# A hybrid retention and attention layer on 8 cores: input tiles laid out as runs of memory, first rows issued by ScalarE, and the rho broadcast moved

## The diff under test

Three things are changed. First, the tensors in HBM are laid out so that each early load, and each half chunk later on, is one unbroken run: before, `x_own`'s first pieces were 2 KB columns out of rows of 8 KB, those of `w_akav` and the halves of a chunk 2 KB out of rows of 4 KB. A whole chunk in turned form is now read as two runs of 256 KB. Second, the loads of `x_own` and of the turned chunk before the core's own are issued by ScalarE's queue, behind the one of `gain`; the weights stay on SyncE's. Third, the broadcast for pair s+1 stands behind P5 and the state of iteration s (for pair s+2 it stood ahead of P3 there), and `scale_a(s + 1, 0)`, both parts of P1's left side and `att_bias` stand at the start of iteration s; some waits change with it.

```diff
--- before.py
+++ after.py
...
@@ -494,20 +494,18 @@
         OUT_UNITS = [(0, 0), (0, 1), (1, 0), (1, 1)]
         STORES = [(t, slice(SEC * c, SEC * (c + 1))) for t, c in OUT_UNITS]
 
+
+        def turned_rows(chunk):
+            return x_turned[ROW_ORDER[chunk], :, :, :].rearrange("h p c -> p h c")
+
         block = ctx.enter_context(nc.Block())
 
         @block.sync
         def _(sp):
             def source(piece):
                 kind, *at = piece
-                if kind == "o":
-                    return x_own
-                if kind in ("x", "h"):
-                    return x_turned[ROW_ORDER[at[0]], :, :]
                 if kind == "n":
                     return x_rows[ROW_ORDER[at[0]], :, :]
-                if BLOCKS[at[0]] == "akav":
-                    return w_akav[at[1], :, :]
                 return w_blocks[[i for i in BLOCKS if i != "akav"].index(BLOCKS[at[0]]), at[1], :, :]
 
             def load_early(i):
@@ -515,8 +513,15 @@
                 if piece == "ident":
                     sp.dma_start(ident, consts[:, C_IDENT:C_IDENT + P]).then_inc(ident_in, 16)
                     return
+                if piece[0] in ("x", "o"):
+
+                    return
+                if piece[1] == AKAV:
+                    raw = w_akav[part[0] // 2, :, :] if part[0] < HALF_KT else w_akav_late
+                else:
+                    raw = source(piece)
                 cols = slice(0, DM) if part is None else tile_cols(piece, part)
-                sp.dma_start(early_home[piece][:, cols], source(piece)[:, cols]).then_inc(early_in[i], 16)
+                sp.dma_start(early_home[piece][:, cols], raw).then_inc(early_in[i], 16)
 
             def load(n):
                 before = [m for m in range(n) if HOME[m] == HOME[n]]
@@ -529,8 +534,14 @@
                             4: (("w", 0, 3), (7,)), 5: (("w", 0, 1), (3,)), 6: (("w", 0, 2), (5,)),
                             7: (("w", 1, 0), (3,)), 8: (("w", 1, 1), (7,))}[HOME[n]]
                     sp.wait_ge(first_lo, FIRST_STEPS.index(kept) + 1)
-                cols = slice(SEC if PIECES[n][0] == "h" else 0, DM)
-                sp.dma_start(piece_home(n)[:, cols], source(PIECES[n])[:, cols]).then_inc(stage_in[HOME[n]], 16)
+                home = piece_home(n)
+                if PIECES[n][0] == "x":
+                    sp.dma_start(home.rearrange("p (h c) -> p h c", h=2),
+                                 turned_rows(PIECES[n][1])).then_inc(stage_in[HOME[n]], 16)
+                elif PIECES[n][0] == "h":
+                    sp.dma_start(home[:, SEC:DM], half(PIECES[n][1], 1)).then_inc(stage_in[HOME[n]], 16)
+                else:
+                    sp.dma_start(home, source(PIECES[n])).then_inc(stage_in[HOME[n]], 16)
 
             def load_t(j):
                 if j == 0:
@@ -551,7 +562,7 @@
                 sp.dma_start(stage[:, N_STAGE, :], source(("n", n))).then_inc(n_in, 16)
 
             def half(chunk, h):
-                return source(("x", chunk))[:, SEC * h:SEC * (h + 1)]
+                return x_turned[ROW_ORDER[chunk], h, :, :]
 
             def load_a1(s):
                 if s == 0:
@@ -753,8 +764,8 @@
                     pe.wait_ge(v_kept, 2)
                 else:
                     pe.wait_ge(a2_scaled, s)
-                if s >= 5:
-                    pe.wait_ge(att_gated, s - 4)
+                if s >= 3:
+                    pe.wait_ge(att_gated, s - 2)
                 nc.tensor.matmul(rho_cols(s), ones, diag[:, :], start=True, stop=True).then_inc(rho_spread, 1)
 
 
@@ -832,9 +843,8 @@
                 pe.wait_ge(att_masked, u + 1)
                 if u >= 1:
                     pe.wait_ge(att_gated, u)
-                if u + 3 < PAIRS:
-
-                    pe.wait_ge(a1_scaled, u + 4)
+
+                pe.wait_ge(a2_scaled, u + 3)
                 for j in range(4):
                     kv_cols = slice(HEAD_DIM * (j % 2), HEAD_DIM * (j % 2 + 1))
                     for e in range(2):
@@ -933,13 +943,15 @@
             plain_state(0)
             product(0)
             for s in range(PAIRS):
+                nxt = s + 1 < PAIRS
 
                 product(nth_product("P5", s) - 1)
                 if s >= 1:
                     pair_state(s - 1)
                 else:
                     plain_state(1)
-                    spread_rho(1)
+                if nxt:
+                    spread_rho(s + 1)
                 if s == PAIRS - 1:
                     ret_score(0)
 
@@ -962,8 +974,6 @@
                 if 1 <= s <= 4:
                     att_turn(s - 1)
                 product(nth_product("P4", s) - 1)
-                if s + 2 < PAIRS:
-                    spread_rho(s + 2)
 
                 product(nth_product("P3", s) - 1)
                 if s <= 3:
@@ -1154,7 +1164,19 @@
                 else:
                     nc.scalar.copy(hi, raw).then_inc(first_hi, 1)
 
+            def load_first(i):
+                piece, part = EARLY_LOADS[i]
+                if piece[0] == "x":
+                    act.dma_start(early_home[piece].rearrange("p (h c) -> p h c", h=2),
+                                  turned_rows(piece[1])).then_inc(early_in[i], 16)
+                else:
+                    raw = x_own[part[0] // 2, :, :] if part[0] < HALF_KT else x_own_late
+                    act.dma_start(early_cols(piece, part), raw).then_inc(early_in[i], 16)
+
             act.dma_start(gain[:, :], g_pre).then_inc(gain_in, 16)
+            for i in range(len(EARLY_LOADS)):
+                if EARLY_LOADS[i][0][0] in ("x", "o"):
+                    load_first(i)
 
             act.wait_ge(half_made, 1)
             nc.scalar.copy(first_act[:, :], minus_half[:, 0:1])
@@ -1212,11 +1234,12 @@
             left_high("P7", 0)
             scale_p1(0)
             t4_high(3)
-            left_high("P1", 1)
             x_square(8)
             for s in range(PAIRS):
                 nxt, late = s + 1 < PAIRS, s == PAIRS - 1
 
+                if nxt:
+                    left_high("P1", s + 1)
                 left_high("P4", s)
                 if late:
                     w_out_high(0)
@@ -1253,8 +1276,6 @@
 
                 if s + 3 < PAIRS:
                     x_square(chunk_a(s + 3))
-                if s + 2 < PAIRS:
-                    left_high("P1", s + 2)
             w_out_high(4)
             act.wait_ge(kv_summed, PLAIN + PAIRS)
             nc.scalar.copy(state, ps_state[:, :]).then_inc(state_kept, 1)
@@ -1388,9 +1409,6 @@
                 raw, here, done = ((a1, a1_in, a1_scaled), (a2, a2_in, a2_scaled))[half]
                 dve.wait_ge(here, 16 * (s + 1))
                 dve.wait_ge(rho_spread, s + 1)
-                if half == 1 and s >= 3:
-
-                    dve.wait_ge(att_summed, s - 2)
                 nc.vector.tensor_tensor(by_head(raw), by_head(raw),
                                         rho_cols(s).unsqueeze(1).to_broadcast([P, HALF_KT, P]),
                                         ALU.mult).then_inc(done, 1)
@@ -1670,16 +1688,16 @@
             for j in range(3):
                 t4_low(j)
             t4_make(3)
-            scale_a(1, 0)
             t4_low(3)
             for s in range(PAIRS):
                 nxt, late = s + 1 < PAIRS, s == PAIRS - 1
 
+                if 1 <= s <= 4:
+                    att_bias(s - 1)
                 if nxt:
+                    scale_a(s + 1, 0)
                     left_low("P1", s + 1)
                 left_low("P4", s)
-                if 1 <= s <= 4:
-                    att_bias(s - 1)
                 if late:
                     w_out_low(0)
 
@@ -1724,8 +1742,6 @@
                 if nxt:
                     left_low("P2", s + 1)
                     make_s4(s + 1)
-                if s + 2 < PAIRS:
-                    scale_a(s + 2, 0)
 
                 if nxt:
                     left_low("P7", s + 1)
@@ -1776,11 +1792,13 @@
     def arg(name, *shape):
         return nc.dram_tensor(name, list(shape), F32, kind="ExternalInput").ap()
 
-    x_own = arg("x_own", P, OWN * DM)
-    x_turned = arg("x_turned", SLOTS, P, DM)
+    x_own = arg("x_own", 2, P, SEC)
+    x_own_late = arg("x_own_late", P, DM)
+    x_turned = arg("x_turned", SLOTS, 2, P, SEC)
     x_rows = arg("x_rows", SLOTS, P, DM)
     w_blocks = arg("w_blocks", len(BLOCKS) - 1, 4, P, DM)
-    w_akav = arg("w_akav", 2, P, DM)
+    w_akav = arg("w_akav", 2, P, SEC)
+    w_akav_late = arg("w_akav_late", P, DM)
     w_pairs = arg("w_pairs", HALF_KT, P, DM)
     w_late = arg("w_late", HALF_KT, P, SEC)
     w_k_late = arg("w_k_late", HALF_KT, P, SEC)
...
@@ -1814,7 +1832,7 @@
 
     def pieces(w, n):
 
-        k = KT // n
+        k = len(w) // P // n
         return np.ascontiguousarray(w.reshape(n, k, P, -1).transpose(0, 2, 1, 3)).reshape(n, P, -1)
 
     def out_pieces(w):
@@ -1822,12 +1840,14 @@
         return np.ascontiguousarray(w.reshape(2, 2, P, 2, SEC).transpose(3, 0, 2, 1, 4)).reshape(HALF_KT, P, DM)
 
```

(27 more changed lines are left out.)

## The computation

```python
def rms_norm(x, g):
    xf = x.astype(jnp.float32)
    y = xf * lax.rsqrt(jnp.mean(xf * xf, axis=-1, keepdims=True) + EPS)
    return (y * g.astype(jnp.float32)).astype(x.dtype)

# x: (1, 2048, 1024); w_in: (1024, 3328); w_out: (1024, 1024), all float32
h = rms_norm(x, g_pre)
proj = jnp.einsum('bsd,dc->bsc', h, w_in)
rq, rk, rv, rg, aq, ak, av, ag = jnp.split(proj, bounds, axis=-1)
# 4 heads of 128: causal products with decay gamma^(i-j), inner in chunks of 128,
# plus the state that earlier chunks leave: sum over j of gamma^(..) k_j v_j^T; per-head GroupNorm
ret = retention(rq, rk, rv) * jax.nn.silu(rg)
# 8 query heads / 2 key heads of 64, window of 128, ALiBi penalty, learned sinks
att = swa_sink_attention(aq, ak, av, sinks) * jax.nn.silu(ag)
out = jnp.einsum('bsc,cd->bsd', jnp.concatenate([ret, att], axis=-1), w_out)
return x + rms_norm(out, g_post)
```

## Where the time went without the edit

| | us |
|---|---|
| median of 3 runs | 302.52 |
| lowest to highest | 301.39 to 304.63 |
| the profiled execution's own time | 301.78 |
| its span on the slowest core | 300.0 |
| spans of the 8 cores | 295.3 to 300.0 |
| TensorE busy with matmuls | 284.5 (95%) |
| VectorE busy | 195.8 (65%) |
| ScalarE busy | 142.9 (48%) |
| granted TensorE clock, mean of each core | 0.983 to 0.996 |

### Profiler output for the unedited kernel

How to read it: one execution, slowest core, us unless ns; L and a number is a source line. 1 busy time by engine, 2 the same in 40 slices (tenths; PEclk the granted TensorE clock), 3 DMA queues, 4 the chain that set the end, 5 groups by cost and what they waited for, 6 DMA issues and landing times.

```text
span 300.0 us, 4822 instructions; the slowest of 8 cores (295.3 to 300.0 us)
## 1 busy us (share of the span) xinstructions
PE 284.5 (95%) x1411; PEld 238.2 (79%) x1411; DVE 195.8 (65%) x393; ACT 142.9 (48%) x291; POOL 13.3 (4%) x25
## 2 busy tenths in 40 slices
PE   6799998999999999997999999999999999999992
PEld 5698886888888888885887887888788898789881
DVE  1495748879988688768269357638935753827543
ACT  3485489987364445537066127325603624234030
POOL 0000110000000100001001001000100000001100
PEclk9999999999999999999999999999999999999998
DMA  6899993973997233234213323311113004542303
GB/s 107 225 341 316 314 343 87 339 234 132 263 313 245 92 140 107 54 133 140 97 35 105 108 70 105 103 40 37 36 35 119 23 12 143 199 134 87 131 4 136
DMA packets 15000, 42.62 MB, mean 142 GB/s; under 512 B 1920, under 2 KB 2048, under 8 KB 14976
## 3 DMA queue, kind: packets, MB, share of 16 engines
q1 hardware_dynamic: 14832, 42.32, 44.0%
q10 hardware_dynamic: 144, 0.00, 0.0%
HBM read 41.27 MB, written 1.05 MB: 141 GB/s over the span
## 4 chain that ended last, share of the span: by engine, by line
PE 54%; DVE 13%; issue 10%; DMA 10%; ACT 10%; DVEq 1%; SPq 0%; ACTq 0%; POOLq 0%; POOL 0%
PE proj L794 27%; PE proj L898 7%; PE proj L693 4%; PE ps_state L733 4%; DMA stage<-x_own 3%; ACT w_sb L1014 3%; ACT x_sb L1088 3%; PE proj L841 3%; DMA biased<-w_pairs 2%; DMA stage<-w_blocks 2%; PE ps_pair L693 2%; PE proj L669 2%; DMA biased<-w_k_late 1%; DMA stage<-x_turned 1%; DVE w_sb L1284 1%
## 5 line engine op out<-in xcount | busy, mean ns | idle before, releaser
L794 PE MATMUL proj<-w_sb,x_sb 128*128 128x512 f32 x504 | 121.0, 395 | 0.5 <-ACT tok L1112 0.5
L794 PEld LDWEIGHTS proj<-w_sb,x_sb 128*128 128x128 f32 x504 | 92.8, 188 | 19.4 <-issue 0.6
L669 PE MATMUL proj<-w_sb,x_sb 128*128 128x512 f32 x336 | 79.2, 393 | 0.9 <-DVE w_sb L1284 0.8
L669 PEld LDWEIGHTS proj<-w_sb,x_sb 128*128 128x128 f32 x336 | 62.3, 188 | 14.5 <-issue 1.7
L1423 DVE TENSOR_TENSOR x_sb<-stage,x_sb 128x512 fp32r<-128x512 f32 x30 | 20.5, 684 | 31.4 <-ACT x_sb L1088 31.2
L1088 ACT CAST x_sb<-stage 128x512 fp32r<-128x512 f32 x30 | 18.6, 622 | 29.1 <-PE proj L794 25.8
L648 POOL TENSOR_TENSOR rs<-zs,minus_half 128x1 f32<-128x1 f32 x16 | 9.9, 626 | 201.1 <-DVE zs L1355 201.1
L1005 ACT ACTIVATE stage<-stage 128x1024 f32<-128x1024 f32 x14 | 14.9, 1066 | 1.4 <-DMA stage<-x_rows 1.4
L1107 ACT COPY tok<-proj 128x512 f32<-128x512 f32 x6 | 3.5, 586 | 24.4 <-PE proj L794 24.4
L733 PEld LDWEIGHTS ps_state<-kv_sb 128*128 128x128 f32 x112 | 13.7, 191 | 0.6
L1423 DVE TENSOR_TENSOR x_sb<-s_sb,x_sb 128x512 fp32r<-128x512 f32 x12 | 8.3, 692 | 8.8 <-ACT x_sb L1088 8.2
(11 more groups left out here) (181 smaller groups left out, 370.4 us busy)
## 6 DMA issues: line engine op xcount, KB each, us to landing
stage<-x_rows SPq DMA_DIRECT2D x17, 512.0 KB, 4.8
stage<-x_turned SPq DMA_DIRECT2D x24, 256.0 KB, 2.6
stage<-w_blocks SPq DMA_DIRECT2D x8, 512.0 KB, 6.2
kv_sb<-w_blocks SPq DMA_DIRECT2D x7, 512.0 KB, 6.9
stage<-w_out_att SPq DMA_DIRECT2D x4, 512.0 KB, 3.8
stage<-w_out_ret SPq DMA_DIRECT2D x4, 512.0 KB, 4.2
biased<-w_pairs SPq DMA_DIRECT2D x3, 512.0 KB, 6.2
stage<-x_turned SPq DMA_DIRECT2D x2, 512.0 KB, 8.9
```

The costliest lines, as they stand in the source:

```text
L669: mm = nc.tensor.matmul(bank[:, 0:width], rows(xp, k), w_part(b, wp, k), start=(first and k == ks[0] and xp + wp == 0), stop=(last and k = ...
L794: mm = nc.tensor.matmul(bank[:, :], left(g, xp)[:, k, :], w_sb[:, RIGHT_SLOT[p], wp, k, :], start=(p in ("P1", "P5", "P2") and k == 0 and ...
```

## Expected

TensorE was taken as nearly always busy from 22 us to the tail, so time is won only where it starts late or waits: 302.5 - 3.5 (front) - 2.3 (broadcast) = 296.7 us, range 293.5 to 300.5.

## Timing with the edit

New time over old: 0.9909, so faster.

The changed kernel took 299.75 us (median of 9 runs, 299.34 to 300.23), against 302.52 us for the kernel before. The ratio is 0.9909 with a 95% interval of 0.9885 to 0.9934, so it is about 0.9% faster. One of the nine executions of the kernel before ran in a slower state, at 334.48 us, and the ratio leaves it out. The forecast was 296.7 us, with a range of 293.5 to 300.5: the way was right and the time lies in the range, but the gain of 2.8 us was a little under half of the 5.8 us forecast, and just short of the 1% to which the forecast gave a chance of 0.80.

What follows compares the result with a forecast made beforehand.

Steps and rivals of the forecast that it cites:

- The front: Opening x_own and akav loads: as unbroken runs, pieces land near 5.5 and 7.5 us; opening products end 4.5 us earlier, 3.5 kept.
- The forecast's own way to a slower end: Five issues hold ScalarE, the front gains nothing, VectorE hands left sides over late: about 305.5 us; slower by over 1%: 0.04.
- The broadcast: Broadcast of rho one iteration later: TensorE's 3.6 us of waits for the diagonal in four places shrink, 2.3 us gained.
- The slack that the forecast saw: Three products, about 8 us, separate the broadcast from the left side needing it, which takes VectorE about 2 us.
- The step from the opening to the end: From 36 to 60 us, transfers, squares and evacuations shift along, so 3.5 us of the opening's 4.5 us is kept.

## Looking back

### Why the prediction was wrong

**The main cause.** The whole measured gain of about 2.8 us (302.52 to 299.75) comes from moving the broadcast of rho; the new way of loading, taken as a whole, costs time. With the broadcast alone moved, the kernel took 297.72 us beside 304.13 for the kernel before on that chip (ratio 0.9799), 6.4 us less. With the new loads alone it took 306.64 us beside the same 304.13 (ratio 1.008), 2.5 us more. The two add up to a gain of 3.9 us, 1 us more than the 2.8 and 3.0 us measured for the whole change; their intervals of over 1 us each way leave room for that. The loads are themselves a gain and a larger loss. The layout gives 3.0 us (297.72 to 294.73 us when the old layout gives way to the new, all on SyncE's queue and with the broadcast moved). ScalarE's queue then takes back 5 to 6 us (from 294.73 us to 299.75 in one set of runs, and 300.80 in another).

**The front: 3.5 us of gain forecast, 2.5 us lost. This step failed.** The forecast took the x_own pieces to be slow because they were cut as 2 KB out of 8 KB rows. It put the first loads at the 323 GB/s of a later stretch and let the pieces land near 5.5 and 7.5 us once they were unbroken runs. The half about the layout was right in kind: from 2 to 10 us the core moved 241 GB/s with the new layout and 151 GB/s with the old one, on one queue in both (over the 8 cores 215 to 243 and 127 to 223). But even so, and with one queue, the second piece was cast at 8.2 to 9.1 us on the 8 cores, not at 7.5: the rate of the first loads was 241 GB/s there, and not 323. The Trainium skill, in DMA: Bandwidth & Descriptors, section Latency and other measured facts, has a row of measurements in which tiles whose rows lie at large power-of-two pitches in HBM are copied more slowly, and advises to lay tiles out contiguously. The pitches measured there are 512 KiB and more; the traces here show a like loss with rows 8 KB and 4 KB apart. Whether the pitch or something else of the old layout is the cause was not isolated.

What the forecast left out is that a second queue changes the order in which bytes arrive. In one queue the order of `EARLY_LOADS` is the order of need. With the rows on ScalarE's queue, SyncE's ran on into the aq weights, needed by TensorE only at 24.9 us, and these shared the DMA engines with the rows. From 8 to 15 us the two queues moved 379 and 381 packets, but 1.38 MB for SyncE and 0.83 MB for ScalarE. By this measure the rows got under 40% of the bytes at the time when TensorE waited for them. The turned chunk was cast at 15.51 us, against 10.08 when all stood in one queue, and the opening ended at 24.92 us instead of 19.07. That the turns go by packets is what the Trainium skill says in DMA: Bandwidth & Descriptors, section Queues, rings and completion order: each DMA engine "round-robins between the queue rows it has work for, at *packet* granularity". The even counts agree. In the kernel with the akav weights on ScalarE's queue they were 161 and 142 from 8 to 11 us, and 234 and 19 from 12 to 15 us, when ScalarE's queue had all but run out.

The forecast's own way to a slower end was that ScalarE would be held by the five issues. They took 0.4 to 0.6 us each, and ScalarE read its table 2.1 us later than before (3.65 against 1.56 us) and began its first work on weights at 5.05 us, where it began at 4.05 us with one queue. That 1 us did not matter: ScalarE stood idle 4.07 us for the second x_own piece soon after. The danger was named on the wrong side of the queue, at the issue and not at the engines that serve it.

**The cost of the queue is not overtaking alone.** With the aq weights held back until the turned chunk had landed, that chunk was cast at 12.36 instead of 15.51 us and the kernel took 297.77 us. With the akav weights on ScalarE's queue and the rows ahead of the aq weights on SyncE's, it took 297.93 us. Both are some 2 to 3 us better than the change, and both 3 us worse than one queue. In the first, TensorE waited 2.7 us for weights, which were issued late. In the second, the akav weights were the late ones, the last at 15.04 us instead of 12.27. What the second queue costs beside the overtaking stays in part open.

Late bytes in the opening also cost clock. In the changed kernel TensorE idled 3.2 us for the second x_own piece; from 12 to 22 us its granted clock was 0.50, which is 1.2 of 2.4 GHz, and after that 1.00. With one queue it was below 1.00 only from 11 to 15 us. The 24 products of the third chunk took 3.27 and 2.76 us where the kernel before took 2.50 and 1.59 us. The record of the kernel before shows a clock of 1.00 all through the opening, but some of its products there took as long as those at 0.50 after the change (12 of them 3.27 us, at 12.52), so that record may be wrong, and the times of the products are the safer measure.

**The broadcast: 2.3 us forecast, 4.9 us and more measured. The mechanism was right, the size was off.** The forecast counted the 3.6 us that TensorE waited for the diagonal and took off a third for waits that would turn up elsewhere. On the slowest core none did: from 105 to 216 us TensorE had no wait at all in the changed kernel, and that stretch of work took 4.9 us less. (In a second profile of the changed kernel, one core did wait once for a diagonal, 0.5 us, and once for a left side, 1.3 us.) The gain also exceeded the recorded waits. Between like instructions, the four broadcasts that TensorE had waited for cost 2.59, 0.96, 0.97 and 1.06 us, with recorded waits of 2.10, 0.46, 0.45 and 0.56 us; one that it does not wait for costs 0.22 us. So each wait cost 0.3 us more than its record. Why was not isolated; ends of matmuls are modelled, so a part may lie in the record.

The slowest core alone does not tell it all. Before, the 8 cores waited between 2.4 and 4.3 us for diagonals, and what followed the start of the first aq product took 276.3 to 279.0 us; with the change it took 272.8 to 273.3 us. Each core gained, by 4.5 us on average, and the spread went from 2.7 to 0.5 us. As the slowest of the cores sets the time, the smaller spread may be why the broadcast alone measured 6.4 us in time and not 4.9; the interval of 4.6 to 7.6 us leaves room for chance too. On one core the longest wait, 1.91 us, cost clock as well: from 136 to 139 us the granted clock was 0.50, and 12 products took 4.57 us that took 2.98 to 3.01 us on the other seven. With the broadcast put back into the changed kernel this happened on two of the 8 cores, after waits of 2.34 and 2.02 us, and one of them was the slowest. Longer waits on other cores, up to 2.84 us, did not bring it on, and what decides it stays open.

The slack that the forecast saw was there: VectorE now waits for the broadcast, up to 3.5 us at a time and 11.2 us in all, and the left side it makes is still ready before TensorE gets to it.

**The sum.** The two errors are of opposite sign: at least 2.6 us too little for the broadcast, and 6.0 us too much for the front (3.5 forecast, 2.5 lost). That the time still fell within the range is luck, as these errors cancelled in part. The step from the opening to the end was right, though: what was won or lost in the opening arrived at the end nearly whole. With the broadcast moved, the span less the start of the first aq product was 272.9 to 273.9 us on the slowest core in four kernels whose openings differed by 5.9 us (19.07 to 24.92). It was 275.6 where weights had been held back, and 275.2 in the second profile of the changed kernel, with its 1.8 us of waits.

### What to carry to other kernels

A queue of transfers is also an order of priority. Before a load is moved to another engine's queue to issue it sooner, ask what the first queue will run on into, and keep all that is needed early in one queue in the order of need as long as the DMA engines are the limit and not the issuing: in the changed kernel the early issues took 0.4 to 0.6 us each, and the landings 4 to 16. When a tensor is cut into pieces, store each piece as a run of its own; this alone was worth 3.0 us of 298. And when a saturated TensorE waits for a small operand at several places, count more than the recorded waits, look at all cores and not only at the slowest, and move the consumer to where the operand has long been ready.

### What was not expected of the hardware

- Two queues with work for the same DMA engines moved equal numbers of packets (379 and 381 from 8 to 15 us, 384 and 388 in a second run), so that the queue with mostly 2 KB rows got 0.83 MB and the one with mostly 4 KB rows 1.38 MB.
- A broadcast for which TensorE had waited 0.45 us by the record cost 0.97 us between like instructions, where one without a wait cost 0.22 us: 0.3 us beyond the record.
- A wait of 1.91 us in the middle of steady work was followed on one core by a granted clock of 0.50 for 3 us, and 12 products took 4.57 us in place of 2.98 to 3.01. A wait of 2.84 us on another core had no such effect.
